# Second buffers for the gates, split output projections, and thirteen weight transfers issued first

**Profiler page.** How to read it: one execution, slowest core, us unless ns; L and a number is a source line. 1 busy time by engine, 2 the same in 40 slices (tenths; PEclk the granted TensorE clock), 3 DMA queues, 4 the chain that set the end, 5 groups by cost and what they waited for, 6 DMA issues and landing times.

```text
span 977.4 us, 26485 instructions; the slowest of 8 cores (974.0 to 977.4 us)
## 1 busy us (share of the span) xinstructions
PE 879.7 (90%) x7104; PEld 629.7 (64%) x7104; DVE 694.9 (71%) x1320; ACT 825.8 (84%) x1603; POOL 431.3 (44%) x830
## 2 busy tenths in 40 slices
PE   0366678999999999999999999999999999999966
PEld 0245465777677676767776776767677767767642
DVE  1154345968687887879686878777787868787782
ACT  1376647999998999999999989999999999898971
POOL 2032232536445362535364453726363644445261
PEclk9978889999999999999999999999999999999988
DMA  9799944314233232414142332334151423413021
GB/s 198 164 155 180 182 73 117 109 53 115 66 93 88 82 91 59 119 39 102 53 114 67 93 88 83 99 56 115 39 117 37 115 66 93 88 40 87 29 76 55
DMA packets 89772, 90.25 MB, mean 92 GB/s; under 512 B 74144, under 2 KB 74528, under 8 KB 87584
## 3 DMA queue, kind: packets, MB, share of 16 engines
q1 hardware_dynamic: 87184, 73.06, 28.2%
q0 software_dynamic: 2448, 15.50, 9.9%
HBM read 69.44 MB, written 16.78 MB: 88 GB/s over the span
## 4 chain that ended last, share of the span: by engine, by line
PE 79%; issue 5%; DMA 5%; ACT 4%; DVE 4%; POOL 1%; DVEq 0%; SPq 0%; ACTq 0%; POOLq 0%
PE pb L247 31%; PE pb L375 20%; PE pb L234 12%; PE pb L263 5%; DMA MX<-mem 3%; PE pb L301 2%; DMA W2G<-w 2%; PE pb L360 1%; PE pb L241 1%; PE pb L349 1%; PE pb L242 1%; ACT LA L612 1%; PE pb L309 1%; PE pb L335 1%; PE pb L332 1%
## 5 line engine op out<-in xcount | busy, mean ns | idle before, releaser
L247 PE MATMUL pb<-ht,W 128*128 128x256 bf16 x3072 | 367.4, 275 | 8.2 <-DVE IU L959 2.8
L247 PEld LDWEIGHTS pb<-ht,W 128*128 128x128 bf16 x3072 | 300.4, 99 | 59.3 <-issue 15.0
L945 DVE SCALAR_TENSOR_TENSOR LU<-pb,PV,LU 128x256 f32<-128x256 f32 x384 | 171.0, 480 | 109.9 <-ACT LU L595 95.4
L234 PE MATMUL pb<-ht,W 128*128 128x259 bf16 x1024 | 138.7, 281 | 6.3 <-issue 2.7
L1269 POOL TENSOR_TENSOR LM<-LM,IU 128x256 f32<-128x256 f32 x128 | 92.8, 740 | 88.3 <-ACT LM L629 88.2
L375 PE MATMUL pb<-W,sgl 128*128 128x512 bf16 x512 | 122.6, 383 | 3.1 <-POOL sgl L1277 3.1
L375 PE MATMUL pb<-W,SGX 128*128 128x512 bf16 x512 | 122.1, 382 | 0.0
L234 PEld LDWEIGHTS pb<-ht,W 128*128 128x128 bf16 x1024 | 99.5, 100 | 34.9 <-issue 13.1
L967 DVE TENSOR_TENSOR_SCAN LM<-LA,HST,LM 128x256 f32<-128x256 f32 x128 | 94.3, 765 | 10.7 <-POOL LM L1269 10.1
L595 ACT ACTIVATE LU<-pb,PV 128x256 f32<-128x256 f32 x128 | 70.7, 557 | 31.3 <-PE pb L234 31.1
L1277 POOL TENSOR_TENSOR sgl<-sgl,LM 128x256 bf16<-128x256 bf16 x128 | 94.4, 738 | 0.0
(11 more groups left out here) (113 smaller groups left out, 1556.9 us busy)
## 6 DMA issues: line engine op xcount, KB each, us to landing
xl<-x SPq DMA_DIRECT2D x64, 512.0 KB, 5.4
out<-xl SPq DMA_DIRECT2D x32, 512.0 KB, 3.0
W<-w POOLq DMA_DIRECT2D x12, 1024.0 KB, 17.7
WKV<-wkv POOLq DMA_DIRECT2D x2, 1024.0 KB, 28.7
W2G<-w SPq DMA_DIRECT2D x2, 1024.0 KB, 15.0
MX<-mem SPq DMA_DIRECT2D x2, 512.0 KB, 19.7
NGB<-rows SPq DMA_DIRECT2D x1, 512.0 KB, 9.0
WAI<-wai POOLq DMA_DIRECT2D x1, 512.0 KB, 16.4
```

Source lines behind the costliest of these rows:

```text
L234: m = e.matmul(out=PB[b][:, 0:T + 3], lhsT=W1[:, P_L + c // 4, dc, (c % 4) * 128:(c % 4 + 1) * 128], rhs=HT[t % 2][:, dc, HALO - 3:HALO + ...
L247: m = e.matmul(out=PB[b][:, off + i * T:off + (i + 1) * T], lhsT=W1[:, piece, dc, (c0 + i) * 128:(c0 + i + 1) * 128], rhs=HT[t % 2][:, dc, ...
L945: m = e.scalar_tensor_tensor(out=LU[:, n % 4, :], in0=PB[b][:, kk:kk + T], scalar=pv(PV_CONVW + 4 * c + kk), in1=LU[:, n % 4, :], op0=ALU. ...
```

**Timings so far.**

| what | before |
|---|---|
| median of 3 runs | 979.69 us |
| profiled execution: time, span of its slowest core | 978.97 us, 977.4 us |
| spans of the 8 cores | 974.0 to 977.4 us |
| granted TensorE clock, die 0 and die 1 | 0.971 and 0.977 |
| busy, share of the span | PE 90%, ACT 84%, DVE 71%, PEld 64%, POOL 44% |
| chain that ended last | PE 79%, issue 5%, DMA 5%, ACT 4%, DVE 4%, POOL 1% |
| DMA | 90.25 MB, mean 92 GB/s |

**Reference program.**

```python
h = rms_norm(x, norm_g)
u, q, k, v, g_lr, q_xa, gate = split(h @ w_in)           # 1024 -> 4624 columns
u = causal_depthwise_conv(u, conv_w, conv_b)             # 4 taps
r, i = sigmoid(u @ w_a + b_a), sigmoid(u @ w_i + b_i)    # 8 heads of 128
log_a = -8 * r * softplus(-lam)
y_lru = scan(exp(log_a), sqrt(-expm1(2 * log_a)) * (i * u))        # h = a*h + b over time
y_gla = gla(q, k, v, g_lr, w_g2, b_g, norm_g)            # chunks of 64, 4 heads, rms_norm per head
y_xa = softmax(q_xa @ km.T / sqrt(128)) @ vm             # km, vm = split(rms_norm(mem, mem_norm_g) @ w_mem_kv)
y = concatenate([y_lru, y_gla, y_xa]) * silu(gate)       # 2048 wide
out = rms_norm(x + y @ w_out, final_norm_g)
```

**Patch.** Every engine's order is rewritten. The pass of the loop keeps its contents but not their order, the loop stops one pass earlier (`range(T0, NT - 1)`), and the work of tiles 13 to 15 that is left stands behind it in a written-out order. Besides:

- SGX has two buffers instead of one, and LM three instead of two (`NLM`). The scratch for the descriptors of GpSimd's transfers is set to 8192.
- `out` is split into `outa` (blocks 0 to 7, from SGL) and `outb` (blocks 8 to 15, from SGX), two parts of one accumulation between which other work may stand. The wait for the first two quarters of W2 is now one for each.
- GpSimd issues the first thirteen weight transfers in one row, ahead of its first norm; before, they were spread over norms, casts and products. The norm of tile 0 goes by halves (`rs0`).
- The squares of tile 1 (`sqa`) and of the memory (`msq`) and some evictions of the start (`hte`, `mte`, `mve`, `vc`) go from ScalarE to VectorE. TensorE no longer waits for WAI and WG4 ahead of its first transpose.
- The last 128 rows are squared, normalised and stored in two halves of 512 columns (`sqh`, `rsh`, `finh`, `sth`).

```diff
-    nc = bass.Bass("TRN2", target_bir_lowering=False)
+    nc = bass.Bass("TRN2", target_bir_lowering=False, dynamic_dma_scratch_size=8192)
...
-        SGX = sb("SGX", [128, 8, T], BF16)
+        SGX = [sb("sgx%d" % i, [128, 8, T], BF16) for i in range(2)]
...
-        LM = sb("LM", [128, 2, 2, T])
+        LM = sb("LM", [128, NLM, 2, T])      
...
-            def out(t, j, nh):
+            def outa(t, j, nh):
                 b = begin(("out", t, j, nh), RA, (d_add, NSUB * t + j + 1) if nh else None)
-                for fc in range(16):
+                for fc in range(8):
                     if fc == 0:
                         e.wait_ge(y_lru, 8 * (t + 1))
-                        e.wait_ge(ld_w2, 16 * 3)
+                    if fc % 4 == 0:
+                        e.wait_ge(ld_w2[fc // 4], 16)
+                    sg, i = gate_buf(t, fc)
+                    e.matmul(out=PB[b][:, :], lhsT=sg[:, i, j * 128:(j + 1) * 128], rhs=W2[:, fc, nh * 512:(nh + 1) * 512], start=(fc == 0), stop=False)
+
+            def outb(t, j, nh):
+                b, _ = slot["out", t, j, nh]
+                for fc in range(8, 16):
                     if fc == 8:
                         e.wait_ge(y_gla, NSUB * t + j + 1)
                         e.wait_ge(d_w2g, 2)
                     if fc == 12:
                         e.wait_ge(y_xa, NSUB * t + j + 1)
+                        e.wait_ge(ld_w2[2], 16)
...
             e.wait_ge(ld_cst, 16)
-            e.wait_ge(ld_wai, 16)
-            e.wait_ge(ld_wg, 16)
             e.wait_ge(p_init, 1)
...
# TensorE, the end of the written-out order
+            ones(15, 0)
+            outa(15, 0, 0)
+            outa(15, 0, 1)
+            outa(15, 1, 0)
+            o(15, 1)
+            outa(15, 1, 1)
+            ones(15, 1)
+            outb(15, 0, 0)
+            pvm(15, 1)
+            outb(15, 0, 1)
+            outb(15, 1, 0)
+            outb(15, 1, 1)
...
# ScalarE
-                if p < 4 and t >= 2:
+                if t >= 2:
                     e.wait_ge(*filled("out", t - 2, NSUB - 1, 1))
-                if p >= 4 and t >= 1:
-                    e.wait_ge(*filled("out", t - 1, NSUB - 1, 1))
...
-            sqa(1, 0)
-            hte(0, 1)
-            msq(0)
             tap0(0, 0)
-            msq(1)
-            glrc(0)
...
# VectorE
             xn(0, 0)
             xn(0, 1)
+            hte(0, 1)
+            sqa(1, 0)
+            msq(0)
             taps(0, 0, 1)
+            sqa(1, 1)
             xn(1, 0)
...
# GpSimd
             e.wait_ge(p_init, 1)
-            e.wait_ge(*x_loaded("A", 0, 1))
+            e.wait_ge(*x_loaded("A", 0, 0))
             w1l(0)
-            e.dma_start(out=WAI[:, :, :, :].rearrange("p a c n -> p (a c n)"), in_=wai_d[:, :]).then_inc(ld_wai, 16)
             wgll()
+            w1l(2)
+            wail()
             w1l(1)
-            rsa(0)
             w1l(7)
-            rsa(1)
-            cast(0, 0)
-            rsm(0)
             w1l(6)
-            cast(0, 1)
-            w1l(2)
-            cast(0, 2)
-            rsm(1)
-            w1l(8)
             wkvl(0)
-            cast(0, 3)
+            w1l(4)
             wkvl(1)
+            w1l(8)
+            w1l(3)
+            w1l(5)
+            rs0(0)
+            rs0(1)
+            halo(1)
+            rsm(0)
+            cast(0, 0)
+            rsa(1)
...
# SyncE
+            mxl(0)
             lxa(1, 1)
-            mxl(0)
             mgl()
             lxa(2, 0)
+            fgl()
+            lxa(2, 1)
             mxl(1)
-            lxa(2, 1)
...
```

More of the change, by code:

```diff
@@ L206, in gate_buf @@
         def gate_buf(t, fc):
-            return (SGL[t % 2], fc) if fc < 8 else (SGX, fc - 8)
+            return (SGL[t % 2], fc) if fc < 8 else (SGX[t % 2], fc - 8)
         def pe_program(e):
@@ new lines, in pe_program @@
+            q(14)
+            g(14, 7)
+            lg(14, 4)
+            lg(14, 5)
+            outa(13, 1, 1)
+            kv(14)
+            lg(14, 6)
+            outb(13, 1, 1)
+            g(14, 2)
+            g(14, 5)
+            g(14, 3)
+            lg(14, 7)
+            g(14, 6)
+            att(14, 0)
+            u(15, 0)
+            att(14, 1)
+            sc(14, 1, 0)
+            sc(14, 1, 1)
+            pvm(14, 0)
+            glr(15)
+            u(15, 1)
+            xq(15, 0)
@@ new lines, in pe_program @@
+            o(14, 0)
+            v(15, 0)
+            u(15, 2)
+            lg(15, 0)
+            lo(15)
+            ones(14, 0)
+            g(15, 1)
+            v(15, 1)
+            g(15, 0)
+            o(14, 1)
+            lg(15, 1)
+            u(15, 3)
+            lg(15, 2)
+            xq(15, 1)
+            outa(14, 0, 0)
+            sc(15, 0, 0)
+            u(15, 4)
+            u(15, 5)
+            ones(14, 1)
+            outb(14, 0, 0)
+            k(15)
+            lg(15, 3)
@@ new lines, in pe_program @@
+            outa(14, 0, 1)
+            pvm(14, 1)
+            sc(15, 0, 1)
+            outb(14, 0, 1)
+            u(15, 6)
+            outa(14, 1, 0)
+            u(15, 7)
+            outb(14, 1, 0)
+            lg(15, 4)
+            lg(15, 5)
+            kv(15)
+            q(15)
+            outa(14, 1, 1)
+            outb(14, 1, 1)
+            g(15, 4)
+            g(15, 7)
+            g(15, 5)
+            lg(15, 6)
+            lg(15, 7)
+            g(15, 2)
+            sc(15, 1, 0)
@@ L905, in act_program @@
                     lnx(t)
+                    ea(t, 0)
+                if 0 <= t - 1 < NT:
+                    gln(t - 1, 1)
+                if 0 <= t < NT:
                     tap0(t, 5)
-        def dve_program(e):
+            gex(13, 1)
+            em(14, 0)
+            el(14, 0)
+            th(14, 3)
+            ea(14, 1)
+            tap0(14, 6)
+            ex(14, 0)
+            em(14, 1)
+            eqk(14)
+            el(14, 1)
+            sqo(13, 0)
+            pe_(14, 0, 0)
@@ new lines, in act_program @@
+            tap0(14, 7)
+            ex(14, 1)
+            pe_(14, 0, 1)
+            silu(14, 4)
+            th(14, 4)
+            silu(14, 7)
+            th(14, 5)
+            th(14, 6)
+            ea(14, 2)
+            em(14, 2)
+            silu(14, 2)
+            silu(14, 5)
+            sqo(13, 1)
+            th(14, 7)
+            silu(14, 3)
+            silu(14, 6)
+            el(14, 2)
+            tap0(15, 0)
+            glrc(15)
+            tap0(15, 1)
+            pe_(14, 1, 0)
@@ new lines, in act_program @@
+            ea(14, 3)
+            ex(14, 2)
+            gsq(14, 0)
+            em(14, 3)
+            pe_(14, 1, 1)
+            xc(15, 0)
+            vc(15, 0)
+            el(14, 3)
+            tap0(15, 2)
+            gln(14, 0)
+            ex(14, 3)
+            gex(14, 0)
+            enx(15)
+            th(15, 0)
+            silu(15, 1)
+            silu(15, 0)
+            vc(15, 1)
+            gsq(14, 1)
+            th(15, 1)
+            tap0(15, 3)
+            th(15, 2)
+            xc(15, 1)
@@ new lines, in act_program @@
+            lnx(15)
+            ea(15, 0)
+            pe_(15, 0, 0)
+            gln(14, 1)
+            em(15, 0)
+            gex(14, 1)
+            el(15, 0)
+            tap0(15, 4)
+            tap0(15, 5)
+            ex(15, 0)
+            th(15, 3)
+            eqk(15)
+            ea(15, 1)
+            em(15, 1)
+            tap0(15, 6)
+            el(15, 1)
+            tap0(15, 7)
+            ex(15, 1)
+            pe_(15, 0, 1)
+            th(15, 4)
+            th(15, 5)
+            ea(15, 2)
@@ new lines, in act_program @@
+            sqo(14, 0)
+            em(15, 2)
+            el(15, 2)
+            ex(15, 2)
+            silu(15, 4)
+            silu(15, 7)
+            th(15, 6)
+            th(15, 7)
+            silu(15, 5)
+            silu(15, 2)
+            ea(15, 3)
+            em(15, 3)
+            el(15, 3)
+            pe_(15, 1, 0)
+            ex(15, 3)
+            silu(15, 3)
+            gsq(15, 0)
+            silu(15, 6)
+            pe_(15, 1, 1)
+            gln(15, 0)
+            sqo(14, 1)
@@ L1219, in dve_program @@
                     taps(t, 4, 5)
-        def pool_program(e):
+            iu(14, 3)
+            cscan(14)
+            ygla(13, 1)
+            res(13, 0, 1)
+            taps(14, 6)
+            yxa(13, 1)
+            mx(14, 0, 0)
+            scan(14, 0)
+            mx(14, 0, 1)
+            kd(14)
+            res(13, 1, 0)
+            scan(14, 1)
+            taps(14, 7)
+            qz(14)
+            xn(15, 1)
+            iu(14, 4)
+            iu(14, 5)
+            upd(14, 0)
+            nrm(14, 0)
@@ new lines, in dve_program @@
+            scan(14, 2)
+            iu(14, 6)
+            upd(14, 1)
+            res(13, 1, 1)
+            upd(14, 2)
+            scan(14, 3)
+            upd(14, 3)
+            mask(14, 0)
+            iu(14, 7)
+            mask(14, 1)
+            mx(14, 1, 0)
```

(168 more changed lines are left out.)

710 lines of the change are left out of this document (400 added, 310 removed).

**Effect.** The kernel now needs 7.0% more time.

| what | before | after |
|---|---|---|
| median | 979.68 us | 1048.88 us |
| ratio to before, 95% interval | | 1.0698 (1.0663 to 1.0733) |
| span of the profiled execution, slowest core | 977.4 us | 1045.0 us |
| spans of the 8 cores | 974.0 to 977.4 us | 1029.9 to 1045.0 us |
| granted TensorE clock over the cores | 0.969 to 0.979 | 0.951 to 0.958 |

The kernel is 7.0% slower, where 3.4% faster was forecast.

What follows compares the result with a forecast made beforehand. TensorE was taken to bound the steady part, left unchanged, and the weights to bound the start; 979.7 us less 24 at the start and 10 at the tail gave 946 us, 8 times in 10 between 930 and 966 us.

Steps and rivals of the forecast that it cites:

- the change was to gain 34: Start and end of the kernel: 24 us saved at the start and 10 us at the tail.
- The steady part I take as unchanged.: From 220 to 850 us: TensorE busy 623.6 of 630 us, so at most part of 6.4 us could return.
- The second buffers: Steady part: second SGX and third LM buffer, with the new orders, could return only part of 6.4 us; none counted.
- I count 24 us: Start: gate weights sooner, so the first output projection starts near 132 us instead of 155.9 us, saving 24 us.
- a hole in the DMA engines' work: Start, 40 to 50 us: DMA engines only 0.24 busy; issuing thirteen transfers first fills about 8 us of DMA time.
- bring the gate weights sooner: Start: TensorE should get the gate weights some 15 us sooner, by the author's estimate.
- Together 10 us: Tail: 8 us of idle time and slow clock saved, and 2 us for the halved last norm and store.
- The way named for a slower kernel: Start: scratch of 8192 holding under thirteen transfers stalls GpSimd, first norm 60 us later, 1015 us total; given little chance.
- the 3 us that I charged for the issues: Start: the first norm waits some 3 us longer while GpSimd issues thirteen transfers, 8 us in all.

**Why the prediction was wrong.**

The main cause of the 69 us is the new order of the loop. With the operations of the loop put back in their old relative order on all five engines, and all else of the change kept, the kernel took 990.86 us instead of 1048.88, and TensorE did 5161 matmuls between 220 and 850 us, as before the change (5162), instead of 4666. That is 58 of the 69 us. The other 11 us are lost at that kernel's start and end, where the change was to gain 34.

- **"The steady part I take as unchanged."** I gave the new orders of the loop no cost. This is the step that failed, and it alone outweighs all others. I took a TensorE that is busy for 623.6 of 630 us as a bound that a new order could at best improve by 6.4 us. It bounds the gain, not the loss. That busy share held only because each hand-off among the engines came in time: the transpose of the keys was issued 11 us before TensorE used them, and a product of VectorE freed its bank of PSUM 0.6 us before the next gate matmul took it. The new order put seven short operations of GpSimd between two products of the recurrence (6.7 us apart instead of 1.0) and the decayed keys behind a final norm and a store. TensorE then waited 25.6 us for that bank and 17.8 us for the keys in the 630 us, and its granted clock was 0.97 in place of 1.00: 41 us more of idle time, and 19 us more for the matmuls themselves. A pass took 59.6 us in the mean instead of 53.6, and 57.6 to 58.8 us where its clock was full.
- **How the two waits share it.** With one product moved forward on GpSimd alone the kernel took 1022.98 us, 26 us less. With the chain of the keys moved forward alone it took 1033.55 us, 15 us less. With both it took 1019.10 us, 30 us less and not 41, with new waits of 1.5 us and less per tile for the gate products, a bank and a cast. Its passes took 57.0 us, all at full clock, so by estimate more than half of the 30 us is the clock that no longer fell. The 39 us that it is still behind the kernel before are in those other places of the order; which of them weighs how much was not tried.
- **The orders belong together.** With GpSimd alone in the new order of the loop and the other four engines in the old one the kernel took 1159.20 us. No share of the 58 us can be given to one engine.
- **The second buffers.** I gave them nothing in the steady part, and with the old order of the loop that was right: they changed 5162 matmuls to 5161. Whether the new order makes use of them was not tried.
- **"I count 24 us" at the start.** Issuing thirteen weight transfers first and taking the blocking squares off ScalarE was to fill a hole in the DMA engines' work and bring the gate weights sooner. The mechanism was half right. GpSimd did issue all thirteen transfers by 12 us, the norm factors of tile 1 were computed at 33.70 us instead of 47.23, and the DMA engines had no hole at 40 to 50 us. But the hole had been of use: before the change the last x tile of the start was issued in it, at 49.82 us, and landed in 3.2 us. In after the same tile, issued at 36.27 us, took 25.8 us beside a weight queue that held 84% of the DMA engines' time. (Before the change too, an x tile and a memory tile issued near 16 us, with that queue full, took 26 to 27 us.) In after ScalarE stood for that tile, and behind ScalarE VectorE and TensorE:

```profile
62.26 1.06 ACT L691 ACTIVATE JUNK<-xl 128x1024 bf16<-128x1024 f32 x1 [13.22 <-DMA xl<-x]
```

```profile
67.79 1.89 PE L239 MATMUL pb<-ht,W 128*128 128x259 bf16 x8 [14.25 <-DVE LU L1189]
```

  The first transpose of the keys took 20.8 us to land beside the same queue, and TensorE stood 6.9 us for it:

```profile
98.03 0.64 PE L330 MATMUL pb<-vt,KTM 64*64 64x128 bf16 x16 [6.94 <-DMA KTM<-KD]
```

  The first output projection began at 150.4 us, 5.5 us sooner and not 24, and by 220 us the kernel was 15 matmuls behind. "DMA: Bandwidth & Descriptors" of the Trainium skill, section "Queues, rings and completion order", states that each DMA engine goes round the queues it has work for, a whole packet at a time. By that rule a small transfer that meets a full weight queue shares the engine with it packet by packet, and the trace agrees: 25.8 us for 512 KB there, beside 4.1 us as the median of all x loads. With the old order of the loop, spreading seven of the thirteen issues over GpSimd's casts changed nothing (ratio to before 1.0099 against 1.0123): the queue stayed as full, 84% in both.
- **"Together 10 us" at the end.** The new order was to fill TensorE's wait for the last recurrences with halves of output projections, and the halved last norm and store to save 2 us. It came to nothing: the last 826 to 828 matmuls took 127 us in both kernels. The 5.4 us wait of the old tail went, but TensorE's last matmul was followed by about 10 us in place of 8.4 us, so the halved norm and store saved nothing that shows, and other waits came in (2.6 us for the masked scores, 2.3 us for a transposed tile).
- **The way named for a slower kernel did not happen.** A scratch too small for thirteen transfers was to make GpSimd stand in its issues. It did not: its timeline shows thirteen of 0.5 to 0.6 us each, back to back, from 5.15 us to the first norm at 12.09 us, with the scratch of 8192. The first norm had begun at 12.09 us before the change too, so the 3 us that I charged for the issues were not paid either. The kernel was slower by 69 us and not by that route.

```profile
10.35 1.67 POOL L1677 DMA_DIRECT2D W<-w  x3
12.09 0.19 POOL L1581 TENSOR_SCALAR VRA<-SSA 128x1 f32<-128x1 f32 x1
```

A diff that rewrites every engine's order deserved a look at the slack of the hand-offs before, which the trace could have given: when each shared value is ready and when it is used.

**What to carry to other kernels.**

Where one engine is 99% busy in a loop of several in-order engines, a reordering has little to gain and much to lose (6.4 us against 68 here): list for each hand-off of the old loop how long before its use it is ready, and see in the new order what has been put ahead of it on its engine, however short. A wait that is taken away shows the next one behind it, so the sum of the waits in a trace is not what removing them brings. Weight transfers issued far ahead fill a queue that small, urgent loads must share, so issue those loads first or let nothing wait for them early; neither was tried here.

**What the runs showed of the hardware that was not expected.**

- Short gaps can cost more than themselves. With 4.2 us of waits per pass the granted clock, 1.00 in each of 12 passes before, was 1.00 in three of 11, 0.97 in four and 0.94 in four. The passes took 57.6 to 58.8 us at 1.00 and 60.9 to 62.0 us at 0.94. With both waits taken away and about 2.8 us of other waits per pass left, it was 1.00 in all 11. With GpSimd alone in the new order, TensorE waited 98.9 us in the 630 and its clock was 0.90.
- The mean busy time of a matmul is no pure measure of the clock: it rose from 0.1208 to 0.1249 us at 0.97, but also to 0.1233 us (596.99 / 4841) at 1.00 with both waits taken away.
- A 512 KB load landed in 25 to 26 us beside GpSimd's full queue, in 3.2 us when the DMA engines stood idle, and in 4.1 us in the median of the whole kernel.
- A DMA transpose issued right behind a 512 KB store and a 512 KB load landed in 5.1 us in the median, and in 2.4 us when it was issued ahead of them.
